# Sixteen row slots until row 208, row counts per stage to match, and the last layer norms behind all rows, in a hybrid attention, recurrence and PEER layer

**Profile.** How to read it: one execution, slowest core, us unless ns; L and a number is a source line. 1 busy time by engine, 2 the same in 40 slices (tenths; PEclk the granted TensorE clock), 3 DMA queues, 4 the chain that set the end, 5 groups by cost and what they waited for, 6 DMA issues and landing times.

```text
span 1504.0 us, 20480 instructions
## 1 busy us (share of the span) xinstructions
PE 1422.2 (95%) x7586; PEld 1278.8 (85%) x7586; DVE 1096.2 (73%) x2286; ACT 370.1 (25%) x1052; POOL 681.0 (45%) x580
## 2 busy tenths in 40 slices
PE   8899999869999989899999899999999999999992
PEld 7798778755556856699999899999999999999992
DVE  1412797988677886999999799999844455555568
ACT  2611213541001011211111587878500000000000
POOL 0000365555566463563526476766733343444441
PEclk9999999787999999999999999999999999999996
DMA  8486887877999979799999899999999999999993
GB/s 338 170 281 224 309 275 286 301 232 249 405 389 380 369 294 340 270 385 371 362 320 360 305 381 408 404 409 406 383 409 409 381 409 409 409 409 409 408 388 139
DMA packets 136339, 518.42 MB, mean 345 GB/s; under 512 B 15792, under 2 KB 18608, under 8 KB 127792
## 3 DMA queue, kind: packets, MB, share of 16 engines
q0 software_dynamic: 82944, 302.03, 53.0%
q1 hardware_dynamic: 53296, 215.09, 37.3%
HBM read 513.88 MB, written 3.15 MB: 344 GB/s over the span
## 4 chain that ended last, share of the span: by engine, by line
PE 63%; DVE 21%; issue 7%; DMA 4%; ACT 3%; POOL 1%; DVEq 0%; SPq 0%
PE bank L889 26%; PE bank L864 12%; PE bank L752 7%; PE bank L844 4%; DVE arena L1267 4%; PE bank L883 3%; DVE arena L1541 3%; DVE arena L1537 2%; PE bank L764 2%; PE bank L766 2%; DVE arena L1278 2%; DVE arena L1546 2%; DVE arena L1588 2%; DMA arena<-u_d,arena 2%; PE bank L785 2%
## 5 line engine op out<-in xcount | busy, mean ns | idle before, releaser
L1762 POOL DMA_INDIRECT arena<-u_d,arena x256 | 330.7, 1292 | 406.8 <-DVE arena L1591 176.9
L1762 POOL DMA_INDIRECT arena<-v_d,arena x256 | 289.3, 1130 | 304.9 <-DVE arena L1278 238.7
L1278 DVE SCALAR_TENSOR_TENSOR arena<-arena 128x1024 f32<-128x1024 f32 x254 | 315.7, 1279 | 128.3 <-DMA arena<-v_d,arena 125.1
L864 PE MATMUL bank<-arena 128*128 128x224 f32 x2048 | 401.4, 355 | 5.1 <-DMA arena<-u_cols_d 5.1
L864 PEld LDWEIGHTS bank<-arena 128*128 128x128 f32 x2048 | 386.7, 192 | 6.1 <-issue 5.3
L889 PEld LDWEIGHTS bank<-arena 128*128 128x128 f32 x2112 | 390.1, 190 | 2.0 <-issue 1.7
L889 PE MATMUL bank<-arena 128*128 128x224 f32 (+2 forms) x2112 | 391.0, 348 | 0.6 <-DMA arena<-v_cols_d 0.6
L1267 DVE CUSTOM_DVE_ANT_0 arena<-arena 128x1024 f32<-128x1024 f32 x288 | 340.4, 1219 | 67.5 <-DMA arena<-u_d,x_eidx 37.1
L844 PE MATMUL bank<-arena 128*128 128x128 f32 (+1 forms) x512 | 115.1, 384 | 1.4 <-ACT arena L1088 1.4
L752 PE MATMUL bank<-arena 128*128 128x128 f32 (+1 forms) x512 | 113.6, 383 | 0.0
L594 PE MATMUL bank<-arena 128*128 128x256 f32 x448 | 102.7, 392 | 7.0 <-ACT arena L978 6.9
(11 more groups left out here) (233 smaller groups left out, 1209.4 us busy)
## 6 DMA issues: line engine op xcount, KB each, us to landing
arena<-w_items_d SPq DMA_DIRECT2D x66, 1024.0 KB, 6.3
arena<-u_cols_d SPq DMA_DIRECT2D x128, 512.0 KB, 6.8
arena<-v_cols_d SPq DMA_DIRECT2D x128, 512.0 KB, 8.2
arena<-u_d,arena POOLq DMA_INDIRECT x256, 7.8
arena<-v_d,arena POOLq DMA_INDIRECT x256, 9.0
arena<-ln_d SPq DMA_DIRECT2D x4, 512.0 KB, 10.6
out_d<-arena SPq DMA_DIRECT2D x8, 256.0 KB, 2.1
arena<-xT_d SPq DMA_DIRECT2D x1, 1536.0 KB, 19.6
```

The costliest lines, as they stand in the source:

```text
L864: last = mm(bank[:, 4 + c % 2, 0:ND], u_buf[:, c % UBUFS, k, :], B.act_in[:, k, P:P + ND], start=k == 0, stop=k == KC - 1)
L1278: v.scalar_tensor_tensor(out=to, in0=rows[:, s, :], scalar=wv[:, k:k + 1], in1=to, op0=ALU.mult, op1=ALU.add).then_inc(row_used, 1)
L1762: pool.indirect_dma_start(rows[:, r % SLOTS, :], None, table, bass.IndirectOffsetOnAxis(index, 0)).then_inc(landed[r % SLOTS // 2], 16)
```

**Timings so far.**

| what | value |
| --- | --- |
| time, median of 3 (lowest, highest) | 1510.39 us (1508.11, 1512.21) |
| profiled execution: its own time, its span | 1505.82 us, 1504.0 us |
| TensorE busy | 1422.2 us, 95% of the span |
| VectorE busy | 1096.2 us, 73% |
| GpSimd busy | 681.0 us, 45% |
| moved over DMA | 518.42 MB, mean 345 GB/s |
| one dot product of a row, L1267, mean | 1219 ns |
| one scaled add of a row, L1278, mean | 1279 ns |
| u row issues, v row issues, median to landing | 7.8 us, 9.0 us |

**Reference program.**

```python
x = layer_norm(ALPHA * x + mixed @ w_out, ln1_g, ln1_b)
q = (x @ wq).reshape(T, 8, 2, 128)
v1, i1 = top_k(q[:, :, 0] @ keys[0].T, 16)          # 128 keys
v2, i2 = top_k(q[:, :, 1] @ keys[1].T, 16)
sc, ci = top_k((v1[..., :, None] + v2[..., None, :]).reshape(T, 8, 256), 16)
e = i1[ci // 16] * 128 + i2[ci % 16]
g = softmax(sc)
hid = einsum('thk,td->thk', u[e], x)                # u, v: 16384 x 1024
out = einsum('thk,thkd->td', g * gelu(hid), v[e])
x = layer_norm(ALPHA * x + out, ln2_g, ln2_b)
```

**Modification.** Rows 0 to 31 get 12 slots, rows up to 207 get 16, later ones 8 as before; a pair of slots goes to the least recently used one. The 16 slots reach over the memory of the first u blocks of `hidden`, so their loads wait until row 208 has been used. Up to row 212 in place of 192 are done in front B, with the marks inside it spread accordingly; 40 in place of 42 follow in tile 1's routing, and 22 in place of 24 in each dense tile's. The 126 in `hidden` stay, so 154 rows are left behind it. The final norms of the dense tiles no longer stand 10 and 4 rows ahead of the end but behind the last row, and the store order goes with them.

```diff
-SLOTS = 8
+SLOTS, MORE_SLOTS = 8, 16
-NORM2_ROW, NORM3_ROW = ALL_ROWS - 10, ALL_ROWS - 4
-ORDER = (0, 2, 3, 1)
-GELU1_AT = 112
+ORDER = (0, 2, 1, 3)
+GELU1_AT = 100
-EARLY_ROWS, TILE1_ROWS, DENSE_ROWS = 192, 42, 24
+EARLY_ROWS, TILE1_ROWS, DENSE_ROWS = 212, 40, 22
+WIDE_FROM, WIDE_END = PARTS0[0] * TOPK, 208
-AT_CUM, AT_SOFT, AT_HGRN, AT_SOFT2, AT_CAUSAL, AT_STATE, AT_REC, AT_MIX, PAIR_STEP = 44, 50, 52, 56, 64, 68, 76, 90, 16
-ODD_STEP, AT_OUT, OUT_STEP, HGRN_STEP, STATE_STEP = 5, 148, 2, 3, 2
+AT_CUM, AT_SOFT, AT_HGRN, AT_SOFT2, AT_CAUSAL, AT_STATE, AT_REC, AT_MIX, PAIR_STEP = 46, 53, 55, 60, 70, 75, 84, 99, 18
+ODD_STEP, AT_OUT, OUT_STEP, HGRN_STEP, STATE_STEP = 5, 164, 2, 3, 2
-GELU_M = 5
+GELU_M = 3
+def row_places():
+    last, times, places = {}, {}, []
+    for p in range(ALL_ROWS // 2):
+        r = 2 * p
+        pairs = SLOTS // 2 if r >= WIDE_END else 6 if r < WIDE_FROM else MORE_SLOTS // 2
+        s = min(range(pairs), key=lambda k: last.get(k, k - pairs))
+        places.append((s, times.get(s, 0) + 1, last.get(s)))
+        last[s], times[s] = p, times.get(s, 0) + 1
+    return places
...
             sp.wait_ge(B.pq_done, 2 * PH)
+            sp.wait_ge(row_used, WIDE_END)
             for c in range(EXPERTS):
                 load_u(c)
...
-                    if done[0] == NORM2_ROW:
-                        dense_norm(0)
-                    if done[0] == NORM3_ROW:
-                        extra_sum()
-                        dense_norm(1)
...
             dve.wait_ge(row_used, ALL_ROWS)
             dve.sem_inc(route_gate, 1)
+            dense_norm(0)
             both_stats(acc[1])
-            norm_scale(len(ORDER) - 1, acc[1], std2_ready, y2_ready, ln2_gb)
+            norm_scale(ORDER.index(1), acc[1], std2_ready, y2_ready, ln2_gb)
+            extra_sum()
+            dense_norm(1)
...
             def fetch(r, table, index):
-                if r >= SLOTS and r % 2 == 0:
-                    pool.wait_ge(row_used, r - SLOTS + 2)
-                pool.indirect_dma_start(rows[:, r % SLOTS, :], None, table, bass.IndirectOffsetOnAxis(index, 0)
-                                        ).then_inc(landed[r % SLOTS // 2], 16)
+                pair, _, before = places[r // 2]
+                if before is not None and r % 2 == 0:
+                    pool.wait_ge(row_used, 2 * before + 2)
+                pool.indirect_dma_start(rows[:, 2 * pair + r % 2, :], None, table, bass.IndirectOffsetOnAxis(index, 0)
+                                        ).then_inc(landed[pair], 16)
```

More of the change, by code:

```diff
@@ L216, in view @@
                                **{k: d for k, d in zip(names[1:], dims[1:])})
-        rows = view(0, SLOTS, D)
+        rows = view(0, MORE_SLOTS, D)
+        places = row_places()
         u_buf = view(32, UBUFS, KC, P)
@@ L313, in build @@
         gexp_done = sem("gexp_done")
-        landed = [sem(f"landed{i}") for i in range(SLOTS // 2)]
+        landed = [sem(f"landed{i}") for i in range(MORE_SLOTS // 2)]
         row_used = sem("row_used")
@@ L1261, in _, with row_landed @@
             steps(lambda: v.tensor_scalar(omlb[:, :], lbv[:, :], -1.0, 1.0, ALU.mult, ALU.add))
+            def row_landed(r):
+                pair, times, _ = places[r // 2]
+                dve.wait_ge(landed[pair], 32 * times)
+                return 2 * pair + r % 2
             def dot_row(r, x, hid, k):
-                s = r % SLOTS
-                dve.wait_ge(landed[s // 2], 32 * (r // SLOTS + 1))
+                s = row_landed(r)
                 v.tensor_tensor_reduce(rows[:, s, :], rows[:, s, :], x, 1.0, 0.0,
@@ L1686, in dense_norm @@
                 norm_var(var2_ready)
-                norm_scale(1 + n, x, std2_ready, y2_ready, ln2_gb)
+                norm_scale(ORDER.index(DENSE[n]), x, std2_ready, y2_ready, ln2_gb)
             def extra_sum():
```

**Effect.** Run time went down by 1.2%.

| | before | after |
| --- | --- | --- |
| median (lowest to highest), 4 runs each | 1511.3 us (1508.11 to 1514.13) | 1489.67 us (1488.74 to 1494.13) |
| profiled execution: own time, span | 1505.82, 1504.0 us | 1489.03, 1487.2 us |

The ratio is 0.9875, with an interval of 0.9855 to 0.9895: the change makes the kernel faster by 1.25%, some 19 us. The medians of four runs each lie 21.6 us apart, which would be a ratio of 0.9857, just inside that interval. The two profiled executions lie 16.8 us apart, as the one of before was among its fastest (25 later runs of it went from 1505.43 to 1513.0 us). What follows splits those 16.8 us.

The account below looks back on a forecast made before the run. TensorE was taken to bound the kernel nearly everywhere, with two places hanging on VectorE: the end and step 66 of `hidden`. The sum was 1510.4 - 13.3 - 4.4 + 1 = 1493.7 us, in a range of 1487 to 1503.

Parts of the forecast that it names:

- the end: After TensorE's last work: ten rows (12.1 us) and tile 1's closing add (about 1.2 us) leave VectorE, saving 13.3 us.
- TensorE's wait: At step 66 of `hidden`: TensorE's 4.4 us wait for the dense routing goes.
- front B: Twenty more rows, 24.8 us of VectorE, are expected to be absorbed, with perhaps 1 us lost.
- `combine`: Beside it, rows are paced by transfers at 2.18 us each; the sum holds no term for it, 0 us.
- The 30 us: With fourteen fewer rows behind `hidden`, the last row ends some 30 us earlier.
- the 7.4 us: In the routing: six rows fewer, at 1.24 us, free 7.4 us of VectorE.
- well before: Near the end: the last row is over well before TensorE's results.
- the waits for transfers: 29.1 + 18.9 us of waits, which twice the slots should shorten, help absorb the twenty rows in front B.
- the 10.5 us of idle time before tile 1's routing: VectorE's idle time there was expected to help absorb the twenty more rows in front B.
- strongest doubt: Front B's waits are of bandwidth, not slots, so twenty rows, 24.8 us, push TensorE; the time would be 1514.5 us.
- The loads of the first u blocks: Their new wait for row 208 costs nothing, since VectorE reaches it before TensorE ends front B.

**Why the prediction was right, and where its terms were off.**

The main cause of the measured gain is that VectorE no longer does gathered rows behind TensorE's last results. From TensorE's last transposes to the end of the span it was 27.0 us before and 13.3 us after; these 13.6 us are most of the 16.8 us between the profiled executions. It takes two things at once. With the norms moved behind the rows alone, the kernel measured 0.999 of before; with the fewer rows but the norms left among them, 0.9973; with both, 0.9875.

The forecast named this cause and sized it well: it expected 1493.7 us, in a range of 1487 to 1503, and 1489.67 us were measured. Its total is in part luck: it added up to 16.7 us and the profiled pair shows 16.8 us, but its terms for the end, for TensorE's wait, for front B and for `combine` were -13.3, -4.4, +1 and 0 us, and -13.6, -7.6, +3.0 and +1.4 us were measured. A gain that it took too small and two losses that it took too small cancel.

- The end. The forecast took ten row operations and one add out of it, 13.3 us, because fourteen fewer rows, paced at 2.18 us each, would be over some 30 us earlier. Measured 13.6 us. The 30 us was too much: with the norms behind the rows and nothing else changed, the last row ended at 1481.0 us, and after the change at 1458.0 us, 23 us earlier, of which about 5 us are that `combine` began earlier. Near the end the rows come faster than at 2.18 us each: in the kernel with the norms alone moved, the last 18 took 25.0 us, 1.39 us each. The last add was over at 1459.2 us, only 2.5 us ahead of the first dense norm; that is thinner than the "well before" of the forecast.
- The wait of TensorE for the routing, at step 66 of `hidden`. The forecast counted the 4.4 us of the wait. It was worth 7.6 us, and this is the term that was mis-sized most: after the wait the granted clock was 0.50, the lower of TensorE's two levels (1.2 of 2.4 GHz), from 839.3 to 843 us, and 0.88 on average up to 853 us; without the wait it was 1.00 from 838 to 843 us, and the work behind took 3.2 us less. The Trainium skill ("TensorE: Matmul & The Clock Gate", "What's actually happening") says that the clock is throttled by default and that activity releases the throttle; the trace agrees, with 0.50 behind the wait and 1.00 again from 847 us, with TensorE at work since 839.3 us. VectorE began tile 1's routing 3.0 us later than before and ended the dense routing 4.2 us earlier, 7.3 us in all, about the 7.4 us that the forecast took for the six rows fewer in the routing. That these rows took the wait away was shown by putting them back into the routing: TensorE waited 3.0 us again, and the ratio was 0.9921 in place of 0.9875.
- The price in front B. The forecast allowed 1 us for twenty more rows; TensorE reached step 66 3.0 us later. One pair of executions doesn't fix this, as the same code differs by 2 to 4 us there; but three executions with the old marks, rows and slots and three with the new ones reached step 66 3.2 us apart on average. The nine more rows that stand before the mix (the steps of front B that gate the branches and add them up) set it back by 7.1 us there: VectorE's waits for its first rows (4.6, 1.3 and 3.0 us) are the same with more slots. A good 4 us came back by the end of the output projection, where TensorE had waited 5.4 us and now waited 2.2 us. Rows taken from before the mix and put behind won nothing: ratio 0.9898.
- What absorbed the rows. The forecast named the waits for transfers and the 10.5 us of idle time before tile 1's routing. The first is right: 48.0 us of such waits became 19.9 us, while the waits for TensorE in the mix grew by 11.4 us. The second missed: the idle time stayed at 9.7 us, because VectorE waits there for scores: the routing began 1.2 us after TensorE began the matmuls for them, at 589.8 us before and at 592.9 us after, and how early VectorE is done with its rows doesn't change that. With 8 slots and all else kept, the kernel measured 0.9956 of before, so the 16 slots carry about 0.8%, 12 us of the gain. The forecast's strongest doubt was that front B's transfers had no bandwidth left; they had some: 343 GB/s from 174 to 700 us, against 325 GB/s before. The longest wait that is left, 6.3 us, comes where the slots go back to eight: row 208 may be fetched only once row 201 has been used, so that GpSimd stood idle for 9.0 us there. It cost nothing here, as VectorE then waits for the scores in any case.
- The loads of the first u blocks, which the change makes wait for row 208. The forecast put them at nothing, and that held: the first was issued at 628.0 us (625.0 before), long after VectorE had done the first 208 rows at 572.5 us, and TensorE waited 4.6 us for it, 5.1 us before.
- `combine`, which the forecast left as it was, took 1.4 us more. In five other kernels of these experiments it took 0.9 to 1.9 us more as well, also in one with 8 slots and in one with the norms among the rows, so it may be that the one execution of before was quick there. It isn't explained.
- Where the rows go decides. The same fourteen rows in `hidden`, where VectorE seemed to have 20 us idle, cleared the end by the same 13.6 us and lost 15.9 us before `combine`, 12.0 us of them in new waits of TensorE for VectorE: 1.0022 of before. VectorE waited 14.4 us for rows there (0.4 before), and the DMA share was 0.99 to 1.00, so most of these rows came with a wait: 23 waits in all. That the transfers were full is read from this share; no run gave `hidden` more than 8 slots, so too few slots are not excluded.

At the end some idle time is left that no run tried to use: the last dense norm begins at 1477.3 us, 3.0 us after the end of TensorE's last transposes, as tile 1's norm (4.7 us) stands before it, although tile 1's rows were complete at 1459.2 us and VectorE stood idle for 7.1 us between.

The profiled pair gives 16.8 us, the timed runs about 19. The difference is that of one execution against a median, and no stage was found for it.

**What to carry to other kernels.**

Work that an engine does behind the last result of the bottleneck is worth its full length, but only if it is both early enough and ahead of whatever waits for that result: fewer rows or a new order alone gave 0.3% and nothing. Before moving work into another stage, look at the transfers there and not just at the engine's idle time: 20 us of idle time at a DMA share of 1.00 had no room for fourteen rows here. When transfers wait for buffers, more buffers can pay. The Trainium skill ("Perfetto Trace Analysis", "Optimization Strategy") says that a gap which repeats on the engine that should be saturated can mean too little on-chip memory for the next tile; here it held for VectorE, which isn't the busiest engine: twice the slots cut its waits for rows from 48.0 to 19.9 us.

**What the runs showed of the hardware.**

- A wait of TensorE can cost more than its own length. Behind one of 4.4 us the next work took 3.2 us more, at a granted clock of 0.50 for 3.7 us and more. The 48 matmuls behind took 9.24 us without a wait, 10.93 us behind one of 3.0 us and 11.40 us behind the one of 4.4 us; but 11.03 and 11.01 us behind 5.4 us in two other kernels, so the extra cost doesn't simply grow with the wait.
- With 16 slots GpSimd issued rows with 0.30 us between issues of mostly 0.94 us, one per 1.24 us, and VectorE did 32 scaled adds in 38.97 us, 1.22 us each, without a wait. With 8 slots, in the same place, eight came in one piece (9.79 us) and the rest in twos, fours and sixes with waits between.
- The same code in front B took different times in different executions: `hidden` began at 632.75, 632.19 and 636.54 us in the three kernels with the old marks and slots, and at 635.32, 637.62 and 637.14 us in the three with the new ones. A shift of 2 us in one pair of profiles isn't a finding there.
